# Output projections with moving rows of 272 columns instead of 264

**Profiler page.** One profiled execution on the slowest core, in us unless ns is written; L12 is line 12 of the kernel. 1 busy time (PEld: TensorE's weight loads), 2 busy tenths in 40 slices (PEclk: granted clock), 3 DMA queues, 4 the chain that ended last, 5 costly groups with the idle time before them and its releaser, 6 DMA issues.

```text
span 1936.7 us, 49691 instructions
## 1 busy us (share of the span) xinstructions
PE 1907.4 (98%) x17624; PEld 1880.7 (97%) x17624; DVE 1306.5 (67%) x2462; ACT 1054.5 (54%) x1970; POOL 148.4 (8%) x270
## 2 busy tenths in 40 slices
PE   9999999999999999999999999999999999999996
PEld 8999999999999999999999999999999999999996
DVE  7887677655665665666688776676565665666666
ACT  6556566544555554545555565664356555545554
POOL 1121110001000000000011111110100000000000
PEclk9999999999999999999999999999999999999998
DMA  7655766546666656565656656755566666666664
GB/s 240 186 161 176 215 199 194 181 133 180 192 208 181 189 173 184 178 184 178 182 179 182 174 174 211 220 175 166 152 193 184 209 190 177 178 182 180 178 184 159
DMA packets 186476, 356.49 MB, mean 184 GB/s; under 512 B 21136, under 2 KB 21616, under 8 KB 186320
## 3 DMA queue, kind: packets, MB, share of 16 engines
q1 hardware_dynamic: 178128, 326.03, 56.2%
q0 software_dynamic: 8192, 28.26, 4.7%
HBM read 341.58 MB, written 12.62 MB: 183 GB/s over the span
## 4 chain that ended last, share of the span: by engine, by line
PE 89%; DVE 4%; ACT 3%; DMA 2%; issue 1%; SPq 0%; DVEq 0%; ACTq 0%
PE acc L1595 28%; PE acc L1596 28%; PE acc L1597 27%; DMA raw<-w_stream 2%; DVE wlo L985 2%; ACT whi L616 1%; DVE wide L1008 1%; DVE share L1066 0%; PE side L1656 0%; PE side L1836 0%; PE side L1864 0%; DMA x<-x_in 0%; PE side L1868 0%; ACT act_hi L621 0%; DVE share L1328 0%
## 5 line engine op out<-in xcount | busy, mean ns | idle before, releaser
L985 DVE TENSOR_TENSOR wlo<-raw,whi 128x512 fp32r<-128x512 f32 x1219 | 832.5, 695 | 481.4 <-ACT whi L616 472.9
L616 ACT ACTIVATE whi<-raw 128x512 fp32r<-128x512 f32 x1219 | 754.9, 629 | 643.8 <-PE acc L1597 507.9
L1595 PE MATMUL acc<-act_hi,whi 128*128 128x264 f32 x3328 | 961.5, 289 | 5.3 <-DVE wlo L985 4.1
L1597 PE MATMUL acc<-act_hi,wlo 128*128 128x264 f32 x3328 | 943.5, 284 | 0.0
L1596 PE MATMUL acc<-act_lo,whi 128*128 128x264 f32 x3328 | 943.1, 283 | 0.0
L1595 PEld LDWEIGHTS acc<-act_hi,whi 128*128 128x128 f32 x3328 | 627.3, 188 | 13.9 <-DVE wlo L985 8.9
L1596 PEld LDWEIGHTS acc<-act_lo,whi 128*128 128x128 f32 x3328 | 628.1, 189 | 0.8
L1597 PEld LDWEIGHTS acc<-act_hi,wlo 128*128 128x128 f32 x3328 | 625.0, 188 | 0.0
L1595 PE MATMUL acc<-y_hi,whi 128*128 128x264 f32 x1536 | 439.5, 286 | 1.1 <-DVE wlo L985 1.0
L1596 PE MATMUL acc<-y_lo,whi 128*128 128x264 f32 x1536 | 435.9, 284 | 0.0
L1597 PE MATMUL acc<-y_hi,wlo 128*128 128x264 f32 x1536 | 434.9, 283 | 0.0
(11 more groups left out here) (290 smaller groups left out, 1112.1 us busy)
## 6 DMA issues: line engine op xcount, KB each, us to landing
raw<-w_stream SPq DMA_DIRECT2D x1220, 256.0 KB, 2.8
state<-ret_in POOLq DMA_DIRECT2D x8, 512.0 KB, 5.5
share<-vrow_out POOLq DMA_DIRECT2D x8, 512.0 KB, 5.9
s_ret<-state POOLq DMA_DIRECT2D x8, 512.0 KB, 4.6
state<-gdn_in POOLq DMA_DIRECT2D x8, 512.0 KB, 5.4
share<-drow_out POOLq DMA_DIRECT2D x8, 512.0 KB, 4.9
s_gdn<-state POOLq DMA_DIRECT2D x8, 512.0 KB, 4.8
x<-x_in SPq DMA_DIRECT2D x4, 528.0 KB, 6.7
```

The source lines that it names most:

```text
L616: sc.activation(whi[:, s, :], raw[:, s, :], ACT.Copy).then_inc(hi_ready, 1)
L985: ve.tensor_tensor(wlo[:, s, :], raw[:, s, :], whi[:, s, :].bitcast(F32), ALU.subtract).then_inc(lo_ready, 1)
L1595: mm(acc[bank][:, 0:N], w_h, hi[:, k0 + k, :], start=first and k == 0, stop=False)
L1597: op = mm(acc[bank][:, 0:N], w_l, hi[:, k0 + k, :], start=False, stop=last and k == UK - 1)
```

**Old kernel.**

- median of 3 runs: 1938.47 us (1937.89 to 1941.29)
- span of the profiled execution: 1936.7 us
- TensorE matmuls busy: 1907.4 us (98%)
- VectorE busy: 1306.5 us (67%)
- ScalarE busy: 1054.5 us (54%)
- GpSimd busy: 148.4 us (8%)
- mean granted TensorE clock: 0.994
- HBM: 183 GB/s over the span

**Computes.**

```python
def _layer(x, ...):
    h = _rms_norm(x, norm_g)
    z = h @ w_in                       # 2048 -> 15368
    ...                                # four mixers: y_ret, y_gdn, y_sc, y_pool (512 wide each)
    ys = jnp.stack([y_ret, y_gdn, y_sc, y_pool], axis=2)
    proj = jnp.einsum('btnc,ncd->btnd', ys, w_branch)
    gates = jax.nn.sigmoid(merge_logits.reshape(Bn, T, N_BRANCH, D_MODEL))
    merged = jnp.sum(gates * proj, axis=2)
    out = x + merged @ w_out           # the output projection, 2048 x 2048
    return out, ...
```

**Patch.** The tables `y_hi` and `y_lo` get rows of 272 elements (1,088 bytes, a multiple of 64) instead of 264 (1,056 bytes). The eight last elements of each row are set to zero once, by GpSimd at the start. All other users see the first 264 columns; the output projections alone stream all 272, into 272 columns of the bank, of which 264 are read.

```diff
+NW = N + NS
...
-        y_hi = sb("y_hi", [KT, N], F32R)
-        y_lo = sb("y_lo", [KT, N], F32R)
+        y_hi_rows = sb("y_hi", [KT, NW], F32R)
+        y_lo_rows = sb("y_lo", [KT, NW], F32R)
+        y_hi, y_lo = y_hi_rows[:, :, 0:N], y_lo_rows[:, :, 0:N]
...
             gp.memset(TU[:, :, :], 0.0)
+            gp.memset(y_hi_rows[:, :, N:NW].bitcast(F32), 0.0)
+            gp.memset(y_lo_rows[:, :, N:NW].bitcast(F32), 0.0)
             gp.memset(ab[:, :], 0.0).then_inc(zeros_set, 1)
...
+                width = hi.shape[2]
                 for k in range(UK):
                     w_h, w_l = whi[:, slot, k * P:(k + 1) * P], wlo[:, slot, k * P:(k + 1) * P]
-                    mm(acc[bank][:, 0:N], w_h, hi[:, k0 + k, :], start=first and k == 0, stop=False)
-                    mm(acc[bank][:, 0:N], w_h, lo[:, k0 + k, :], start=False, stop=False)
-                    op = mm(acc[bank][:, 0:N], w_l, hi[:, k0 + k, :], start=False, stop=last and k == UK - 1)
+                    mm(acc[bank][:, 0:width], w_h, hi[:, k0 + k, :], start=first and k == 0, stop=False)
+                    mm(acc[bank][:, 0:width], w_h, lo[:, k0 + k, :], start=False, stop=False)
+                    op = mm(acc[bank][:, 0:width], w_l, hi[:, k0 + k, :], start=False, stop=last and k == UK - 1)
...
-                    blocks(unit, 0, TURN, held(pe, l * BANK_USES + BK_O + h), y_hi, y_lo, ready=mlo_ready)
+                    blocks(unit, 0, TURN, held(pe, l * BANK_USES + BK_O + h), y_hi_rows, y_lo_rows, ready=mlo_ready)
```

**Estimate beforehand.** TensorE was taken to bound the output projections; 1,536 matmuls growing 3.3 to 3.7 ns each add 5.1 to 5.6 us, with alignment and fills free. Forecast 1943.5 us, range 1930 to 1946.5.

**Effect.**

| | before | after |
|---|---|---|
| median (9 runs each) | 1938.76 us (1936.99 to 1941.29) | 1946.28 us (1941.43 to 1950.78) |
| span of the profiled execution | 1936.7 us | 1943.5 us |
| TensorE matmuls busy | 1907.4 us | 1914.8 us |
| mean granted TensorE clock | 0.994 | 0.994 |

A forecast was written before the change was run, and what follows sets the result against it.

The forecast's parts named there:

- the bound: Second layer's output projections: TensorE busy all 73.00 us at clock 1.00, so any matmul gain or loss reaches the program's end.
- the price of eight columns: Output projections' 1,536 matmuls: each grows by 3.3 ns (3.7 if the whole step scales), together 5.1 to 5.6 us.
- The two rivals: Output projections: step not set by column count, near 1938.5 us (same: 0.27); full last stretch, about 1931 us (faster: 0.29).
- something other than the column count: Output projections: weight load or whole stretches of 16 columns set the step; time stays near 1938.5 us (same: 0.27).
- filling a last stretch of 16: Output projections: a half-filled stretch costs much of 10.6 ns; full, step about 116 ns, kernel about 1931 us (faster: 0.29).
- the alignment by itself should give nothing: Output projections' table rows: triples of matmuls on one row take 0.36 or 0.37 us whichever row, so alignment changes nothing.
- The sum: Output projections in two layers: eight more columns on 1,536 matmuls add 5.1 to 5.6 us; alignment and zero fills add nothing.
- the 10.6 ns above 110.0 ns: Output projections: of each 120.6 ns step, 264 columns at 2.4 GHz explain 110.0 ns; 10.6 ns are something else.

**Why the time rose by 8 us and not by 5.**

**The main cause.** The 1,536 matmuls of the output projections are back to back on TensorE, and with 272 columns each starts 126.1 ns after the one before it instead of 120.8. A layer's output projections take 96.72 us instead of 92.68, 8.1 us in two layers; the measured ratio of 1.0043 (1.0032 to 1.0054) is 8.3 us. The prediction had expected 3.3 to 3.7 ns a matmul, 5.1 to 5.6 us, and a time of 1943.5 us. Two causes add up to the 5.27 ns. Longer rows alone, with 264 columns streamed, raised the step in this stage by 1.94 ns (to 122.78 ns), 3.0 us in two layers. Eight more columns on the same rows, zeros that are streamed like any others, raised it by another 3.32 ns (to 126.10 ns), 5.1 us. With 272 columns on rows of 280 elements the step rose by 4.46 ns, 6.8 us. So the columns are the larger part on rows of this length, and the longer rows are the rest.

**Right: the bound.** The prediction said that TensorE alone sets this stage and that whatever a matmul gains or loses goes straight to the end. After the change TensorE is still busy for all 73 us of the stretch it was read from, at the granted clock of 1.00, its 2.4 GHz level, while VectorE and ScalarE have become a little idler (48.14 and 37.97 us, before 50.06 and 39.94).

**Right in size, in part by luck: the price of eight columns.** The prediction put 3.3 ns on them, 8 / 2.4, and leaned on wide-format matmuls that lasted 377 ns for 256 and 384 ns for 264 columns. That is 7 ns for eight columns, twice the 3.3, and of recorded durations instead of distances between starts; it shows no more than that columns are paid for. On rows of 272 elements the columns cost 3.32 ns in this stage. But the same eight columns from rows equally far apart cost 4.9 ns with all other engines idle (121.1 and 126.0 ns), and the eight columns up to 264 cost 2.5 ns in this stage (118.3 ns when only 256 were streamed). The agreement to a tenth of a nanosecond is luck; that there is a price, and no gain at whole stretches of 16, is not. The two rivals fell in the matmuls run by themselves: something other than the column count, such as the weight load, does not set the step at this width (128 and 192 columns both take some 111.5 ns, a floor, but 264 take 121.1 and 272 take 126.0), and filling a last stretch of 16 saves nothing (256, 264, 272, 280 and 288 columns take 118.2, 121.1, 126.0, 129.6 and 132.7 ns).

**Wrong: "the alignment by itself should give nothing".** This is the step that failed. The sum had no term for the longer rows; 1.94 ns a matmul was measured in this stage, 3.0 us in two layers. The kernel with the longer rows and 264 columns had stages of 94.17 us instead of 92.68; its ratio was 1.0011 (1.0000 to 1.0021). The sum therefore came to 5.1 to 5.6 us where 8.1 was lost. The zero came from a reading of the timeline: triples of matmuls on one row took "0.36 or 0.37 us whichever row it is". Times rounded to 10 ns, over six triples, cannot carry that. The unrounded starts of the whole second stage, averaged by row (ns for the three matmuls on it, 16 rows of a table), say otherwise; the third line is from the earlier stage of the same execution as the second:

```
rows of 264, 264 streamed: 357 363 366 356 359 367 361 371 | 357 363 366 356 359 367 361 371
rows of 272, 264 streamed: 366 363 375 369 | 366 363 375 369 | ... (four times the same)
  the same, earlier stage: 366 364 363 363 364 360 361 365 | 366 364 363 363 364 360 361 365
rows of 272, 272 streamed: 382 374 382 375 | 382 374 382 375 | ... (four times the same)
rows of 280, 272 streamed: 371 376 376 375 379 372 376 374 | 380 373 377 371 380 378 382 375
```

At one width the triples differ by up to 15 ns, more than the 10 ns (three times 3.3) that the eight columns were to cost, and longer rows change their pattern and their mean. But a row has no fixed price by its place. An earlier product in each layer streams 264 columns from the same two tables, row by row in the same order; in the kernel with the longer rows it took 121.1 ns a step, against 120.8 ns with the rows of before, so that there the longer rows cost 0.3 ns. Nor is the place of a row within 256 bytes what counts: rows of 1,120 bytes (280 elements) come back to the same place after eight, yet their triples differ by up to 10 ns from those eight rows on. Alignment has no sign of its own either: by themselves, 264 columns took 121.1 ns from multiples of 64 bytes and 121.8 ns from 32 bytes on, and 272 columns took 126.0 and 125.3 ns. And the distance between the tables of high and low parts is not it: with 512 bytes put between them the stage kept its 94.17 us with rows of 272 and its 92.68 us with rows of 264.

**What stays open.** The longer rows cost the output projections 1.9 ns a matmul, and the earlier stage 0.3 ns; why is not shown. The other engines' traffic alone does not explain it. In the earlier stage VectorE was busy for 13.70 of 17.44 us, ScalarE for 10.42 us and the DMA engines for 58%, and the step was the same 121.1 ns as in matmuls with nobody else at work. One difference is on record and was not tested: the earlier stage breaks off after every 192 matmuls for a few of another kind, while the 768 of the output projections run without a break. The split of the 5.27 ns into rows and columns therefore holds for this stage and not in general.

**The excess over the columns.** The prediction left open what the 10.6 ns above 110.0 ns are. They belong to the stream of matmuls itself: with all other engines idle, 264 columns still took 121.1 ns. The Trainium skill, page "TensorE: Matmul & The Clock Gate", section "Back-to-back issue gap", gives N / 2.4 + 2.5 ns for an isolated warm gap, which it sets apart from a stream of weight loads and matmuls like this one; an estimate by it would be 112.5 ns here. The stream is 8.6 ns above it at 264 columns and 16 ns above its 215.8 ns at 512 (231.7), so the measurement decides for this format. The Trainium skill, same page, section "LDWEIGHTS (loading the stationary operand)", gives the columns of the weights divided by 1.2, an estimate of 106.7 ns for 128. The floor of 111.4 to 111.6 ns, the same for 128 and 192 moving columns, lies 5 ns above that; no run varied the weights, so that the floor is the weight load is not shown.

**What to carry to other kernels.**

In this stream of back-to-back matmuls padding columns were paid for; round a width up only where a measured curve by width shows a saving, and here it showed none above 256. A change of row pitch is a change of its own, worth 1.9 ns a matmul in one stage here and 0.3 ns in another, so time it by itself, in every stage that reads the rows, before judging what rides on it. To judge nanoseconds that repeat hundreds of times, divide a whole stage by its steps; a few rounded lines of a timeline hide differences as large as the effect.

**What the runs showed of the hardware that was not expected.**

- The step of these fp32r matmuls in this three-matmul pattern is not fixed by the width: from the same rows of 272 elements, 264 columns took 122.8 ns in one stage and 121.1 ns in another of the same execution, and with rows of 264 the triples took 356 to 371 ns, depending on the row.
- The pattern is steady: in five executions that streamed 264 columns the stage was 92.68 us for rows of 264 or 94.17 us for rows of 272, to 0.01 us, whatever the total time did.
- There is a floor of some 111.5 ns a matmul: 128 columns cost as much as 192. From 256 to 288 columns the step rises by 14.5 ns for 32 columns, 0.45 ns a column; from 288 to 512 by 99.0 ns for 224, 0.44 ns a column, both above the 0.417 ns of the 2.4 GHz clock.
